# A decoder step on eight cores: the second tile's input projection woven into the first tile's delta rule

## The chip, the cores and the metric

The program runs on the 8 cores of one Trainium2 chip. Each core has a matrix engine (TensorE, PE in the rows), a vector engine (VectorE, DVE), an activation engine (ScalarE, ACT), GpSimd (POOL), and SyncE (SP), whose queue and GpSimd's issue the transfers. Every engine executes its own list of instructions in order and waits at semaphores. The metric is the device time of the slowest core, in microseconds. All cores run the same program on their own part of the batch.

## The reference, cut to what matters

One step of a 2-layer decoder: layer 0 mixes tokens by a gated delta rule, layer 1 by pooling, and a gated ConvFFN follows each. Per core: one prompt of 2048 tokens plus 16 meta tokens, and 16 sample sequences of 8 tokens. The part that the change moves is the head of layer 0:

```
h = rmsnorm(x, norm_mix[0])
proj = h @ w_in                                   # 1024 -> 4112: q, k, v (3072), z (1024), b, a (16)
q, k, v = silu(causal_dwconv(conv_prev, proj[..., :3072], conv_w))   # depthwise, width 4
q, k = l2norm(q) * 128**-0.5, l2norm(k)
beta = sigmoid(b);  g = -exp(A_log) * softplus(a + dt_bias)
o, S = gated_delta_rule(q, k, v, g, beta, S0)     # 8 heads of 128, chunked; S (128 x 128 per head) is carried
o = o * rsqrt(mean(o*o) + EPS) * norm_w * silu(z)
x = x + o @ w_out
```

In the delta rule each chunk needs the inverse of a unit triangular matrix per head, `T = (I + lower)^-1`. Then `v_new = T(v beta) - T(k beta exp(G)) S`, the output, and the new state S, which the next chunk needs.

## The kernel before, in words

**Tiles.** The tokens are cut into six tiles (`TILES`, L173): tile 0 has 272 columns, tiles 1 to 4 have 384, tile 5 has 256 and the 128 sample columns. A tile passes through these stages: load (transposes, norm), projection P, delta rule, output projection O, ConvFFN of layer 0 (U0, D0), pooling mixer, ConvFFN of layer 1 (U1, D1), output. Activations lie with channels on the partitions.

**Stages.** `woven` (L532) runs for each k three stages: A is O, U0 and D0 of tile k, with the load of tile k+2 among U0 and D0; B is the pooling mixer of tile k beside the projection of tile k+2; C is U1 and D1 of tile k. Into A and C the chunk steps of a later tile are woven: `weave` (L264) hands out so many steps of `side` per weight of `main`. Every engine has its own generators (`pe_...`, `act_...`, `dve_...`, `pool_...`, `sp_...`) and weaves them at the same places, so the order on each engine is fixed when the program is built.

**Before the first stage A.** Load and projection of tile 0; its decay factors (`pe_decay` and its kin, L1093 to L1217, parts 0 to 3); then the load of tile 1, 31 slots, woven with all 171 chunk steps of tile 0 (L554 on PE); then the projection of tile 1 alone (L555), then its last decay parts. Stage A of tile 0 carries the 189 chunk steps of tile 1.

**Projection.** 32 groups of 128 output channels (`PFC`: three q/k/v groups, then one z group). A group is 8 matmuls into a PSUM bank (L965). For a q/k/v group ScalarE copies the bank with the last tap's weight (L1003), VectorE adds the three other taps (L1049, called at L1037), and ScalarE takes the Silu of a channel group two earlier (L994). For a z group ScalarE's Silu reads the bank (L1008). VectorE's three taps stand in its order at the same slot as the group's matmuls. In the ConvFFN (`dve_up`, L1355) they stand one and two slots later. GpSimd squares q and k (L932) for the l2 norms.

**Chunk steps.** A chunk of 128 tokens has 61 steps: exponentials g and d, transposes k and v, products kq and kk, li, then the inverse by doubling, y, b and t at levels up to 7 for each half of the heads, and v, S, o for the state. One step is some matmuls on PE into one of two banks (`R_A`, banks 4 and 5), then one reader: VectorE for y (mask, L2115), ScalarE for b and t (copy, L2022). Tile 0 has one chunk of 16 tokens (38 steps) and two of 128.

**Weights.** 97 pieces stand in float32 in DRAM. They pass through a ring of 7 slots, `WS`. GpSimd's queue fetches a float32 piece and casts it (`pool_weight`, L704), SyncE's queue fetches a bfloat16 copy (`sp_weight`, L722) from `w16`. A piece is written to `w16` from the ring in one tile (`kept_in`), except the 16 pieces of the projection, which GpSimd's queue converts from DRAM to DRAM among tile 0's chunk steps (`pool_convert`, L719, issued at L2169). Pieces are fetched 6 ahead, each when the piece before has been used.

Of the kernel before, what the change touches and what calls it, by code (L numbers as in the profile page):

```python
# [95 lines left out]
NW = 7  # L96
# [96 lines left out]
def kept_in(p):  # L193

    return 0 if p < 16 else p % 3
# [109 lines left out]
class Program:  # L305
# [58 lines left out]
    def layout(self):  # L364
# [38 lines left out]
        b["QKVZ"] = A([128, 32, TW], BF16)  # L403
        self.within(r_small)
# [31 lines left out]
        b["stg"] = A([128, 3, D], F32)  # L436
        self.within(r_h)
# [54 lines left out]

    def build(self):
# [48 lines left out]
    def tensor(self, e):  # L542
# [23 lines left out]
    def scalar(self, e):  # L566
# [11 lines left out]
        weave((self.act_load(act, 1, s) for s in range(LOAD_SLOTS)), side[0], LOAD_SLOTS, len(self.sched[0]), 0, 0)  # L578
        for _ in self.act_proj(act, 1, None):
            pass  # L580
        self.act_decay(act, 1, 2)
        self.act_decay(act, 1, 3)
# [7 lines left out]
    def vector(self, e):  # L590
# [16 lines left out]
        weave((self.dve_load(dve, 1, s) for s in range(LOAD_SLOTS)), side[0], LOAD_SLOTS, len(self.sched[0]), 0, 0)  # L607
        for _ in self.dve_proj(dve, 1, None):
            pass
        self.dve_decay(dve, 1, 2)  # L610
# [9 lines left out]
    def gpsimd(self, e):  # L620
# [19 lines left out]
        weave((self.pool_load(pool, 1, s) for s in range(LOAD_SLOTS)), side[0], LOAD_SLOTS, len(self.sched[0]), 0, 0)  # L640
        for _ in self.pool_proj(pool, 1, None):
            pass
        self.pool_decay(pool, 1)
# [78 lines left out]
    def sp_weight(self, sp, n):  # L722
# [13 lines left out]
        if stage == "P":  # L736
            sp.wait_ge(S["cw"], W_BASE["M"])
        else:
            home = self.place[kept_in(p), stage, i]
            sp.wait_ge(S["ws%d" % (home % NW)], home)  # L740
# [28 lines left out]
    def sp_rows(self, sp, k):  # L769
        S, stg = self.S, self.b["stg"]  # L770
        if 1 <= k <= 2:
# [1543 lines left out]
```

## Time and profile before

| quantity | value |
|---|---|
| runs | 2396.11, 2398.94, 2574.8 us |
| median | 2398.94 us |
| the profiled execution's own time | 2394.06 us |
| its span on the slowest core | 2392.5 us |
| busy: PE, DVE, ACT, POOL | 82%, 67%, 50%, 37% |
| chain that ended last: PE, DVE, issue, ACT | 53%, 17%, 11%, 7% |

The table's shares are averages over the whole span. The stages differ much, so the rows below take the first 480 us in pieces.

### The profile page before, as it was taken

The page shows a single profiled execution, that of the slowest core. Times are in us where ns is not written, and L with a number is a line of the kernel's source. Part 1 is how long each engine was busy: PE and PEld are TensorE (multiplying, and loading weights), DVE is VectorE, ACT ScalarE, POOL GpSimd, SP SyncE. Part 2 cuts the span into 40 slices and gives each one's busy share as a digit, 9 for nine tenths or more (in the row PEclk, how much of TensorE's full clock was granted, in tenths as well). Part 3 has the DMA queues.
Part 4 walks back from the last instruction along what each step waited for, and adds up shares of the span by engine and source line. Part 5 has one row for each costly group of instructions (what it writes and reads, how often), then busy time and mean ns, then how long its engine had stood idle before and what let it go on. Part 6 is the DMA issues. An engine that isn't in the chain of part 4 may idle for free.

```text
span 2392.5 us, 47901 instructions; the slowest of 8 cores (2373.6 to 2392.5 us)
## 1 busy us (share of the span) xinstructions
PE 1964.9 (82%) x15242; PEld 1265.0 (53%) x15242; DVE 1608.7 (67%) x3084; ACT 1191.9 (50%) x2198; POOL 886.6 (37%) x1044
## 2 busy tenths in 40 slices
PE   6667777687888978988879998888999658898598
PEld 4444455545655645665545665545656334565265
DVE  5456666487557697667688577687586647484784
ACT  3345467346447447557357467347556133252152
POOL 4221333254424354423354323443232735322421
PEclk9677889989899999999999999999999689899598
DMA  9972766739997847886756743524544689846143
GB/s 186 132 90 80 159 112 114 156 101 175 177 216 160 202 129 154 181 221 162 195 141 178 187 161 114 160 98 143 159 153 148 131 153 255 269 139 183 37 136 124
DMA packets 153610, 369.08 MB, mean 154 GB/s; under 512 B 29026, under 2 KB 62818, under 8 KB 152801
## 3 DMA queue, kind: packets, MB, share of 16 engines
q1 hardware_dynamic: 109688, 267.34, 35.2%
q0 software_dynamic: 43680, 98.68, 28.1%
q8 instruction: 132, 2.16, 0.4%
q14 instruction: 110, 0.90, 0.2%
HBM read 406.90 MB, written 66.64 MB: 198 GB/s over the span
## 4 chain that ended last, share of the span: by engine, by line
PE 53%; DVE 17%; issue 11%; ACT 7%; DMA 5%; POOL 3%; SPq 2%; DVEq 0%; ACTq 0%; POOLq 0%
PE pb L1302 22%; PE pb L1422 12%; DVE arena L1049 7%; PE pb L1934 3%; DMA WS<-wts 2%; PE pb L1718 2%; PE pb L1311 2%; DVE U L865 2%; PE pb L1921 2%; ACT arena L2022 2%; PE pb L965 1%; PE pb L851 1%; DMA w<-WS 1%; SPq L743 1%; DVE arena L1565 1%
## 5 line engine op out<-in xcount | busy, mean ns | idle before, releaser
L1049 DVE SCALAR_TENSOR_TENSOR arena<-pb,vecs_sb,arena 128x384 f32<-128x384 f32 (+2 forms) x1488 | 819.6, 571 | 195.7 <-ACT arena L1332 111.5
L1302 PE MATMUL pb<-U,WS 128*128 128x386 bf16 (+1 forms) x4224 | 770.7, 327 | 42.8 <-DVE arena L1049 15.1
L1302 PEld LDWEIGHTS pb<-U,WS 128*128 128x128 bf16 x4224 | 400.6, 100 | 281.5 <-issue 75.4
L1332 ACT ACTIVATE arena<-pb,vecs_sb 128x384 f32<-128x384 f32 (+1 forms) x528 | 344.6, 656 | 349.4 <-PE pb L1302 312.4
L1403 POOL TENSOR_TENSOR arena<-arena 128x384 bf16<-128x384 f32 (+1 forms) x264 | 253.2, 960 | 483.8 <-ACT arena L1353 436.3
L1422 PE MATMUL pb<-arena,WS 128*128 128x384 bf16 (+1 forms) x2112 | 360.2, 322 | 17.5 <-DVE arena L1049 7.7
L2022 ACT ACTIVATE arena<-pb 128x512 bf16<-128x512 f32 (+1 forms) x461 | 257.0, 581 | 219.4 <-PE pb L1934 148.9
L965 PE MATMUL pb<-U,WS 128*128 128x387 bf16 (+3 forms) x1536 | 276.9, 334 | 46.7 <-DVE arena L1049 23.7
L1422 PEld LDWEIGHTS pb<-arena,WS 128*128 128x128 bf16 x2112 | 204.7, 99 | 131.1 <-issue 21.9
L2115 DVE TENSOR_TENSOR arena<-pb,msk 128x512 bf16<-128x512 f32 (+1 forms) x238 | 155.4, 670 | 127.6 <-PE pb L1921 127.1
L712 POOL DMA_DIRECT2D WS<-wts x182 | 105.0, 578 | 359.2 <-PE pb L1302 102.6
L965 PEld LDWEIGHTS pb<-U,WS 128*128 128x128 bf16 x1536 | 150.5, 101 | 161.4 <-issue 82.7
L837 POOL TENSOR_TENSOR sqF<-xT 128x384 bf16<-128x384 f32 (+1 forms) x120 | 99.1, 826 | 317.4 <-DVE xT L1452 185.5
L845 ACT ACTIVATE sqF<-xT 128x384 bf16<-128x384 f32 (+1 forms) x120 | 60.7, 506 | 285.5 <-DVE xT L1452 149.1
L1452 DVE TENSOR_TENSOR xT<-pb,xT 128x384 f32<-128x384 f32 (+1 forms) x96 | 51.6, 538 | 180.7 <-PE pb L1422 180.3
L1934 PE MATMUL pb<-arena 128*128 128x128 bf16 (+1 forms) x1472 | 139.3, 228 | 32.2 <-DVE arena L2115 15.9
L1934 PEld LDWEIGHTS pb<-arena 128*128 128x128 bf16 (+1 forms) x1472 | 104.8, 101 | 75.3 <-issue 53.1
L1353 ACT ACTIVATE arena<-arena 128x384 f32<-128x384 f32 (+1 forms) x264 | 131.7, 499 | 8.5 <-DVE arena L1049 6.7
L1525 POOL TENSOR_TENSOR arena<-arena 128x398 f32<-128x398 f32 (+8 forms) x120 | 101.4, 853 | 71.3 <-DVE U L1607 29.6
L994 ACT ACTIVATE arena<-arena 128x384 bf16<-128x384 f32 (+1 forms) x144 | 72.1, 505 | 83.0 <-DVE arena L1049 66.6
L1003 ACT ACTIVATE arena<-pb,vecs_sb 128x384 f32<-128x384 f32 (+1 forms) x144 | 80.3, 558 | 43.0 <-PE pb L965 42.1
L1921 PE MATMUL pb<-arena 128*128 128x128 bf16 (+1 forms) x808 | 76.7, 225 | 29.2 <-ACT arena L2022 19.3
(210 smaller groups left out, 2407.8 us busy)
## 6 DMA issues: line engine op xcount, KB each, us to landing
WS<-w SPq DMA_DIRECT2D x264, 512.0 KB, 4.3
WS<-wts POOLq DMA_DIRECT2D x120, 512.0 KB, 8.7
WS<-w SPq DMA_DIRECT2D x130, 352.0 KB, 4.0
w<-WS SPq DMA_DIRECT2D x48, 512.0 KB, 6.7
WS<-wts POOLq DMA_DIRECT2D x62, 352.0 KB, 6.2
w<-WS SPq DMA_DIRECT2D x32, 352.0 KB, 5.9
w<-wts POOLq DMA_DIRECT2D x17, 512.0 KB, 17.0
arena<-xp SPq DMA_DIRECT2D x15, 512.0 KB, 9.5
```

What stands on the lines that cost most here:

```text
L712: pool.e.dma_start(out=self.WS[:, n % NW, 0:c], in_=self.wts[W_BASE[stage] + i, :, 0:c]).then_inc(*self.S["wp%d" % (n % NW)].mark(n))
L965: i = pe.e.matmul(out, lhsT=w[:, kc, c0:c0 + 128], rhs=xn[:, kc, o:n + 3], start=(kc == 0), stop=(kc == 7))
L1049: i = dve.e.scalar_tensor_tensor(out=out[:, off:off + m], in0=pb[:, off + tap:off + tap + m], scalar=w, in1=out[:, off:off + m], op0=ALU.m ...
L1302: ins = pe.e.matmul(pb[:, 0:n + 2], lhsT=w[:, ab, kc, :], rhs=xn[:, kc, 0:n + 2], start=(kc == 0), stop=(kc == 7))
L1332: act.e.activation(out=b["t0"][s % 6][:, 0:n], in_=self.ring.of(k, sg, "up", s)[:, 2:2 + n], func=AF.Identity, bias=self.vcol(fcb, fc), sc ...
L1353: act.e.activation(out=b["sa"][i % 3][:, 0:n], in_=b["t0"][2 * i % 6][:, 0:n], func=AF.Silu).then_inc(*S["silu"].mark(k, sg, i))
L1403: pool.e.tensor_tensor(out=b["hT"][:, i, 0:n], in0=b["sa"][i % 3][:, 0:n], in1=b["t0"][(2 * i + 1) % 6][:, 0:n], op=ALU.mult).then_inc(*S[ ...
L1422: ins = pe.e.matmul(pb[:, 0:n], lhsT=w[:, j, :], rhs=b["hT"][:, i, 0:n], start=(i == 0), stop=(i == 21))
L1921: i = mm(p[0:L, sl(hh)], lhsT=v["LI"][0:L, sl(h)], rhs=idb if lev == 1 else B[0:L, sl(h)], start=True, stop=True)
L1934: i = mm(p[0:L, sl(hh)], lhsT=a[0:L, sl(h)], rhs=c[0:L, sl(h)], start=True, stop=True)
L2022: cp = lambda out, in_, sc=1.0: act.e.activation(out=out, in_=in_, func=AF.Copy, scale=sc)
L2115: tt(out=h3(out[0:L, cs], L), in0=h3(P()[0:L, 0:4 * L], L), in1=m, op=ALU.mult).then_inc(*mark(k, "A", j, "-" + name))
```

## The change

Tile 1's load and projection are one chain, `first`, into which the 171 chunk steps of tile 0 are woven by weight: 31 for the load, 448 for the projection. Since the steps read tile 0's q, k, v, z while tile 1's are written, tile 0's lie in a second place, `QKVZ0`: 22 channel groups in the third x tile, 10 in the third normed tile, which belong to tile 2 later. Tile 1's projection takes PSUM banks 0 to 3, the steps keep 4 to 7. Tile 1's decay factors move from the projection's end into the 8 groups of tile 0's output projection, and tile 1's chunk steps begin only behind these groups. The projection's pieces are fetched in float32 for tiles 0 and 1 and written to `w16` from the ring in tile 1; the 16 conversions are gone, the one of the mixer's piece stays. The rows of tile 2 are loaded after tile 1's norms have been summed, since GpSimd's squares of tile 1 (`sq1`) lie in their region. The edits on ScalarE, VectorE and GpSimd that are left out here repeat those on PE.

```
@@ kept_in
-    return 0 if p < 16 else p % 3
+    return 1 if p < 16 else p % 3
@@ layout
+        n0 = TILES[0].NT
+        x2 = self.xT[2].rearrange("p a b -> p (a b)").bitcast(BF16)
+        b["QKVZ0"] = (x2[:, 0:22 * n0].rearrange("p (a b) -> p a b", b=n0), self.Uf[2][:, 0:10 * n0].rearrange("p (a b) -> p a b", b=n0))
...
+        b["sq1"] = A([128, 16, TW], BF16)
@@ woven
-                    weave(main, side[j], self.TOTAL[stage], steps, 13 * (DECAY_T + 1) if pos == 0 and j > 1 else 0, 30)
+                    weave(main, side[j], self.TOTAL[stage], steps, (13 * (DECAY_T + 1) if j > 1 else 8 * self.W_O) if pos == 0 else 0, 30)
@@ tensor (scalar, vector and gpsimd alike)
-        weave((self.pe_load(pe, 1, s) for s in range(LOAD_SLOTS)), side[0], LOAD_SLOTS, len(self.sched[0]), 0, 0)
-        for _ in self.pe_proj(pe, 1, None):
-            pass
-        self.pe_decay(pe, 1, 2)
-        self.pe_decay(pe, 1, 3)
+        first = itertools.chain((self.pe_load(pe, 1, s) for s in range(LOAD_SLOTS)), self.pe_proj(pe, 1, None))
+        weave(first, side[0], LOAD_SLOTS + self.W_MIX, len(self.sched[0]), 0, 0)
@@ in_f32, kept
-        return k == 0 or i < NW - 1 and k == 1 if stage == "P" else k <= kept_in(W_BASE[stage] + i)
+        return k <= kept_in(W_BASE[stage] + i)
...
-        return stage != "P" and k == kept_in(W_BASE[stage] + i)
+        return k == kept_in(W_BASE[stage] + i)
@@ sp_rows
-        if 1 <= k <= 2:
-            sp.wait_ge(S["tr"], k - 1, "L", 7)
+        if k == 1:
+            sp.wait_ge(S["tr"], 0, "L", 7)
+        elif k == 2:
+            sp.wait_ge(S["zpe"], 1, "ss")
@@ pe_proj
+            ring = R_UP if k == 1 else R_P
...
-                if idx == 29:
+                if idx == 29 and k != 1:
                     self.pe_decay(pe, k, 1)
@@ act_proj
-            if k:
+            if k > 1:
                 act.wait_ge(S["cdve"], k - 1, "B", len(self.jobs[k - 1]) - 1, "-t")
@@ pe_pre (pool_pre, act_pre, dve_pre alike)
+            if k == 0 and dc in (0, 4, 7):
+                self.pe_decay(pe, 1, (0, 4, 7).index(dc) + 1)
@@ pool_chunk
-            if k == 0 and step % 7 == 6 and step // 7 < 17:
-                self.pool_convert(pool, (list(range(16)) + [W_BASE["M"]])[step // 7])
+            if k == 0 and step == 6:
+                self.pool_convert(pool, W_BASE["M"])
```

**TensorE, the inverse of tile 0's second chunk of 128.** Rows name the line, the operation, the tile written and read, and the shape; L1921 and L1934 (L1932 and L1945 in the changed file) are the steps y and b or t, four matmuls each. Before:

```order
L1921 MATMUL pb<-arena 128x128 x8
L1934 MATMUL pb<-arena 128x128 x16
L1921 MATMUL pb<-arena 128x128 x8
L1934 MATMUL pb<-arena 128x128 x8
L1940 MATMUL pb<-arena 128x128 x8
```

And in the changed kernel, at the same place in the chunk:

```order
L1945 MATMUL pb<-arena 128x128 x12
L1932 MATMUL pb<-arena 128x128 x8
L969 MATMUL pb<-U,WS 128x387 x8
L1945 MATMUL pb<-arena 128x128 x16
L1932 MATMUL pb<-arena 128x128 x4
L969 MATMUL pb<-U,WS 128x387 x8
```

A projection group of tile 1 (L969, L965 before) now stands behind every five steps, and cuts the six steps of a level at a different place each time.

**VectorE, the same chunk.** L2126 (L2115 before) is the mask of a step y, L1053 (L1049 before) a tap of the projection. Before, where only masks and, for this chunk, the norm of tile 1 (L865) stand in a row:

```order
L2115 TENSOR_TENSOR arena<-pb,msk 128x512 x4
L865 SCALAR_TENSOR_TENSOR U<-xT,vecs_sb,rsP 128x384
L2115 TENSOR_TENSOR arena<-pb,msk 128x512 x2
L865 SCALAR_TENSOR_TENSOR U<-xT,vecs_sb,rsP 128x384
L2115 TENSOR_TENSOR arena<-pb,msk 128x512 x2
```

And in the changed kernel:

```order
L2126 TENSOR_TENSOR arena<-pb,msk 128x512 x4
L1053 SCALAR_TENSOR_TENSOR arena<-pb,vecs_sb,arena 128x384 x3
L2126 TENSOR_TENSOR arena<-pb,msk 128x512 x3
L1053 SCALAR_TENSOR_TENSOR arena<-pb,vecs_sb,arena 128x384 x3
L2126 TENSOR_TENSOR arena<-pb,msk 128x512
```

Each q/k/v group puts three taps in front of the masks that follow, and the first of the three waits for ScalarE's copy of the group's bank.

**GpSimd, tile 0's chunks.** L2186, L2190 and L2197, L2201 are its shares of a chunk. Before, the conversions (L720) stand among them:

```order
L720 DMA w<-wts 16x16384 x3
L837 TENSOR_TENSOR sqF<-xT 128x384
L720 DMA w<-wts 16x16384
```

And in the changed kernel fetches into the ring (L714) and squares (L935) stand there:

```order
L2197 TENSOR_TENSOR arena<-arena,msk 128x1024
L714 DMA WS<-wts 128x2048
L935 TENSOR_TENSOR arena<-arena 128x384 x3
L714 DMA WS<-wts 128x2048 x2
L935 TENSOR_TENSOR arena<-arena 128x384 x3
```

Each fetch waits until TensorE has used the piece before it.

## Rows read from the trace of the kernel before

**Rows 1.** Busy us by stretch: length, PE, PEld, DVE, ACT, POOL, PEclk, DMA share, GB/s.

```profile
81.00:106.00 25.00, 17.23 (x202) 12.16 (x202) 8.81 (x20) 5.54 (x23) 8.79 (x16) 0.50 0.91 114
106.00:154.00 48.00, 34.40 (x291) 24.38 (x289) 21.09 (x31) 22.20 (x42) 14.15 (x15) 0.68 0.97 110
154.00:211.00 57.00, 33.73 (x278) 22.55 (x277) 32.91 (x42) 23.17 (x43) 9.49 (x6) 0.65 0.21 38
211.00:258.00 47.00, 45.64 (x323) 26.42 (x321) 39.62 (x66) 26.91 (x52) 16.53 (x22) 0.95 0.68 173
258.00:271.00 13.00, 3.34 (x19) 2.23 (x18) 5.60 (x17) 7.66 (x17) 2.44 (x11) 0.71 0.84 187
298.00:417.00 119.00, 87.73 (x844) 68.79 (x844) 73.31 (x137) 81.13 (x148) 42.83 (x52) 0.92 0.62 115
422.00:470.00 48.00, 38.85 (x389) 30.75 (x388) 19.64 (x37) 18.55 (x34) 12.36 (x16) 0.94 0.81 161
```

**Rows 2.** Timeline, one level of the inverse in tile 0's last chunk (start, us).

```profile
178.10 1.38 DVE L2115 TENSOR_TENSOR arena<-pb,msk 128x512 bf16<-128x512 f32 x2 [0.25 <-PE pb L1921]
...
179.62 2.71 ACT L2022 ACTIVATE arena<-pb 128x512 bf16<-128x512 f32 x4 [1.67 <-PE pb L1934]
...
182.48 1.38 DVE L2115 TENSOR_TENSOR arena<-pb,msk 128x512 bf16<-128x512 f32 x2 [2.47 <-PE pb L1921]
```

**Rows 3.** Chain of waits, the same chunk: start us, us, what.

```profile
198.44 0.61 ACT arena L2022
199.04 0.14 issue
```

**Rows 4.** Timeline of PE: the squares' sums, tile 1's decay matmuls, first and last output group.

```profile
255.60 1.34 PE L1106 MATMUL pb<-ones,arena 128*128 128x1 bf16 x48
...
264.48 0.59 PE L1114 MATMUL pb<-arena,cst 128*128 128x24 f32 x2 [4.87 <-DVE arena L1197]
...
270.29 0.40 PE L1126 MATMUL pb<-idb,arena 128*72 128x128 bf16 x2 [4.79 <-POOL arena L1168]
270.52 1.98 PE L1718 MATMUL pb<-U,WS 128*128 128x272 bf16 x8
...
290.47 1.09 PE L1718 MATMUL pb<-U,WS 128*128 128x272 bf16 x8
```

**Rows 5.** Timeline of PE, load of tile 0 and its first projection group.

```profile
16.64 6.71 PE L788 MATMUL pb<-cst,arena 128*128 128x128 f32 x24 [16.64 <-DMA arena<-xp]
27.04 3.27 PE L965 MATMUL pb<-U,WS 128*128 128x275 bf16 x8 [1.77 <-DVE U L865]
```

**Rows 6.** Timeline of PE: tile 2's projection; groups in a row.

```profile
529.40 4.16 PE L965 MATMUL pb<-U,WS 128*128 128x387 bf16 x24
```

**Rows 7.** Groups by shape, 0 to 420 us: busy us, mean ns, idle before.

```profile
L1049 DVE SCALAR_TENSOR_TENSOR arena<-pb,vecs_sb,arena 128x384 f32<-128x384 f32 x72 | 42.7, 615 | 8.2 <-ACT arena L1003 2.9 <-DVE arena L1049 0.5
L1003 ACT ACTIVATE arena<-pb,vecs_sb 128x384 f32<-128x384 f32 x24 | 13.8, 575 | 11.3 <-PE pb L965 11.0
L994 ACT ACTIVATE arena<-arena 128x384 bf16<-128x384 f32 x24 | 12.4, 520 | 10.2 <-DVE arena L1049 10.1
```

**Rows 8.** Timeline of PE: two groups of U0, and one chunk step among D0.

```profile
408.37 2.02 PE L1302 MATMUL pb<-U,WS 128*128 128x274 bf16 x8
...
411.39 1.10 PE L1302 MATMUL pb<-U,WS 128*128 128x274 bf16 x8
...
434.67 0.39 PE L1934 MATMUL pb<-arena 128*128 128x128 bf16 x4
```

**Rows 9.** Timeline of ACT among tile 1's chunk steps.

```profile
403.33 1.28 ACT L2042 ACT_TABLE_LOAD   x1
```

**Rows 10.** DMA issues, 0 to 420 us: count, KB each, median us to landing.

```profile
WS<-wts POOLq DMA_DIRECT2D x48, 512.0 KB, 10.8
w<-wts POOLq DMA_DIRECT2D x17, 512.0 KB, 17.0
...
w<-WS SPq DMA_DIRECT2D x8, 512.0 KB, 5.2
```

More of the change, by code:

```diff
@@ L436, in layout @@
         b["stg"] = A([128, 3, D], F32)
+        self.within(r_h)
+        b["sq1"] = A([128, 16, TW], BF16)
         self.within(r_h)
@@ L577, in scalar @@
         self.act_decay(act, 0, 3)
[L578 to L582, printed above, removed]
+        first = itertools.chain((self.act_load(act, 1, s) for s in range(LOAD_SLOTS)), self.act_proj(act, 1, None))
+        weave(first, side[0], LOAD_SLOTS + self.W_MIX, len(self.sched[0]), 0, 0)
         for k in range(NTL):
@@ L606, in vector @@
         self.dve_decay(dve, 0, 2)
[L607 to L610, printed above, removed]
+        first = itertools.chain((self.dve_load(dve, 1, s) for s in range(LOAD_SLOTS)), self.dve_proj(dve, 1, None))
+        weave(first, side[0], LOAD_SLOTS + self.W_MIX, len(self.sched[0]), 0, 0)
         for k in range(NTL):
@@ L639, in gpsimd @@
         self.pool_decay(pool, 0)
[L640 to L643, printed above, removed]
+        first = itertools.chain((self.pool_load(pool, 1, s) for s in range(LOAD_SLOTS)), self.pool_proj(pool, 1, None))
+        weave(first, side[0], LOAD_SLOTS + self.W_MIX, len(self.sched[0]), 0, 0)
         for k in range(NTL):
@@ L735, in sp_weight @@
         p = W_BASE[stage] + i
[L736 to L740, printed above, removed]
+        home = self.place[kept_in(p), stage, i]
+        sp.wait_ge(S["ws%d" % (home % NW)], home)
         self.piece_wait(sp, n - NW)
@@ L871, in pool_halo @@
             pool.wait_ge(S["xh"], k - 1, sg)
+        if k == 2 and sg == "P":
+            pool.wait_ge(S["cdve"], 0, "B", len(self.jobs[0]) - 1, "-t")
         if sg != "P":
@@ L993, in tail @@
             act.wait_ge(S["cv"], k, "P", c, "end")
-            act.e.activation(out=b["QKVZ"][:, c, 0:n], in_=b["t0"][c % 6][:, 0:n], func=AF.Silu).then_inc(*S["silu"].mark(k, "P", c))
+            act.e.activation(out=self.qkvz(k, c)[:, 0:n], in_=b["t0"][c % 6][:, 0:n], func=AF.Silu).then_inc(*S["silu"].mark(k, "P", c))
         done = 0
@@ L1007, in act_proj @@
                 else:
-                    act.e.activation(out=b["QKVZ"][:, fc, 0:n], in_=pb[:, 0:n], func=AF.Silu).then_inc(*S["z"].mark(k, fc))
+                    act.e.activation(out=self.qkvz(k, fc)[:, 0:n], in_=pb[:, 0:n], func=AF.Silu).then_inc(*S["z"].mark(k, fc))
                 if st.last and idx % 4 == 3:
@@ L1096, in pe_decay @@
         if part == 1:
-            pb = self.ring.take(pe, R_NM, (k, "lg"), S["zd"], k, "epsq")
+            pb = self.ring.take(pe, R_DECAY if k == 1 else R_NM, (k, "lg"), S["zd"], k, "epsq")
             pe.wait_ge(S["wba"], 0)
@@ L1703, in pool_pre @@
                     self.pool_sq(pool, k, "F0", dc - 2)
+            if k == 0 and dc == 5:
+                self.pool_decay(pool, 1)
             yield self.W_O
@@ L1734, in act_pre @@
                 self.act_sq(act, k, "F0", dc - 1)
+            if k == 0 and dc in (0, 4, 7):
+                self.act_decay(act, 1, (0, 4, 7).index(dc) + 1)
             yield self.W_O
@@ L1752, in dve_pre @@
                 self.dve_final_norm(dve, k - 1, dc)
+            if k == 0 and dc in (0, 2, 4):
+                self.dve_decay(dve, 1, dc // 2)
             yield self.W_O
@@ L2081, in dve_chunk @@
         S, b, st = self.S, self.b, TILES[k]
[L2082 removed]
+        ONT = self.U[k % 3]
         mark = S["cdve"].mark
```

31 lines of the change are left out of this document (17 added, 14 removed).

## The prediction, on record before the changed kernel ran

> **What bounds the kernel now.** The page's chain gives PE 53%, VectorE 17% and 11% issue as a mean over stages that differ. So I read busy time by stretch for the part that the change touches. A row of [rows 1] gives the stretch, its length, each engine's busy time, then granted clock and DMA share. Up to 211 us tile 0's chunk steps set the pace: PE is busy for 34 of 57 us with a clock of 0.65, the other engines less, so nobody is full. That is a chain of short steps. From 211 to 258 us the projection runs alone, PE 45.6 and VectorE 39.6 of 47. From 258 to 271 the decay factors wait on one another. Next I read one level of the chain in the timeline [rows 2]: two masks start at 178.10, four ScalarE reads at 179.62, the next masks at 182.48. Six steps take 4.38 us, 0.73 each. With 0.6 us in a reader and 0.14 us per hand-over [rows 3], this is two steps in flight in two banks; a third must wait until the first has been read.
>
> Hence 81 to 211 costs 130 us, the projection 47, the decay 12.5: 189.5 us before the first output group at 270.5 [rows 1, 4]. The change puts the middle 47 us into the first 130. What this is worth is not read from idle shares, since the work enters in-order queues among the chain's steps.
>
> **The load of tile 1.** It now carries only 11 of the small chunk's steps. Tile 0's load took 10.4 us from the first transposes to the first group for 272 columns [rows 5]; for 384 that makes 14.7. The stretch to 106 held the small chunk's 38 steps, 0.66 us each [rows 1]; eleven at about 0.5, since part lies beside, are 5. Sum **20 us**.
>
> **The projection among the steps.** 6 groups stand among the small chunk's other steps, 26 among the 133 of the two large ones, about one per five. PE does a group in 1.39 us at full clock (24 matmuls in 4.16, [rows 6]); at the clock of 0.9 that mixed stages get I take 1.5. Behind a q/k/v group ScalarE copies 0.58 and, if a Silu is ready, 0.52; VectorE then has three taps of 0.62 [rows 7], done 2.9 us after the group (0.14 + 0.58 + 0.14 + 2.06). Five steps by hand from these, with 0.39 us for a step's matmuls [rows 8] and 0.6 to 0.7 for its reader:
>
> - masks last among the five: ScalarE reads steps 1 and 2 by 2.44, the banks release step 5's matmuls at 3.24, the next group starts at 3.46. With the group's 1.5 the period is 4.96;
> - masks first: they stand behind the taps, 2.92 to 4.3, and the reads that need them follow. The next group starts at 5.24, period 6.74.
>
> The six ways in which a five cuts a six give 6.7 twice, 6.1, 5.4 and 5.0 twice: 5.8 on average. A z group has no taps and gives 4.3. Three to one, 5.45 us a group: 26 x 5.45 = **142 us**. For the 6 groups among small steps (readers of 0.2) the floor is VectorE's 2.9, the ceiling 5.0; I take 4: **24 us**.
>
> The method can be tried on a stretch that the trace has: D0 puts a group of 11 matmuls behind 3.4 steps, with no tap at its side. By hand 3.0 us a period; 48 us for 16 groups is 3.0 [rows 1].
>
> **What levels leave out.** The large chunks took 105 us (106 to 211) against 133 x 0.73 = 97: +8. Silu and Exp now alternate. By the order of functions about 12 table loads stand in the stretch, against four before (one at the projection, three in its decay); one is 1.28 us [rows 9]. Eight more are 10 us of ScalarE, half beside other work: +5. Together **13 us**. The Trainium skill ("ScalarE: Activation LUTs", What ACT_TABLE_LOAD costs) puts a switch at about 2.66 us with its drain and asks to batch by table set, which speaks against this weave; with that price the term would be some 6 us larger. The row shows a load of 1.28 us, and the sum goes by it.
>
> Sum: 20 + 24 + 142 + 13 = 199 us where 189.5 stood: **+9.5**. Moving 47 us into the chain thus buys nothing by my working: each group costs the chain about as much as it cost alone, 1.5 us of PE before the next step can start and 2.9 before the next mask.
>
> **Decay among the output groups.** The chain from the sums of squares (256.9) to the transposes (270.3) is 13.4 us, about 3 of them two last groups [rows 4]. It now starts 3 us into the 8 groups and ends near 13.5; PE waits there, for part 3 stands in its queue ahead of the norm's sums. The norm then takes about what it took from the last output group to U0, 290.5 to 298, less a chunk step: 6.5 [rows 4]. U0 can start after 20, where it took 27.5 (270.5 to 298) with 24 chunk steps: **-7.5**. GpSimd's splits there stand ahead of nothing late. If the eight groups did not cover the chain at all, it would be +3.
>
> **Denser steps behind.** 183 of tile 1's 189 steps now share U0 and D0, 165 before. U0 ran 44 groups in 119 us and D0 16 in 48 [rows 1], 2.7 and 3.0 us a group with 2.4 and 3.4 steps. 12 more steps in U0 at 0.65 are +8, 6 in D0 at 0.7 +4: **+12**. Free if banks stood idle (0), 0.95 each at most (+17).
>
> **Weights and queues.** 16 conversions go, 10 more float32 fetches and 16 writes from the ring come; 10 bfloat16 fetches go. Before, 16 conversions ran at a DMA share of 0.91 to 0.97 over 73 us, 4.3 us each [rows 1, 10]. Fetches at that price and writes at 2 to 5 us need 100 to 150 us of the projection's 166, six pieces ahead: hidden, **0**. SyncE now waits for tile 1's sums before tile 2's rows; only O's first write is queued behind, and the rows have 17 us to land: 0. Fetches in GpSimd's queue wait for a group ahead of its chunk shares (2.1 to 2.4 us each); inside the 13.
>
> **Sum.** +9.5 - 7.5 + 12 = **+14 us** on the profiled execution's 2394: 2408. The median lies 5 us above it, so **2413 us**. 2% is 48 us, about what a measurement of this kernel tells from no change.
>
> **Rivals.**
> - **Groups hide as in D0.** There a group adds 0.5 us to its steps. If VectorE's taps cost the chain only 0.3 more, 26 x (3.7 + 0.8) + 6 x 3.3 = 137 in place of 166: total -15, **2384**. For it: VectorE is busy 63 of the 130 us [rows 1]. Against: its taps wait for the group's copy, in D0 they had none. Chance 0.22.
> - **The two regimes overlap fully.** The steps keep their 130 us: 59.5 saved, 4.5 given back: **2344**. VectorE's sum is 63 and 44 for 72 taps of 0.615 us [rows 7], 107 of 130, so no engine forbids it; two banks and in-order queues do. The Trainium skill ("Perfetto Trace Analysis", Optimization Strategy) advises to interleave regimes with different contended engines, as this change does. Chance 0.05.
> - **Slower: TensorE stays at its low level.** Steps alone had 0.50 to 0.68, mixed stages 0.92 [rows 1]. One group per five steps lies between none and one per 2.4 (U0). A U0 group took 2.02 us at the low level, 1.10 at the high one [rows 8]. Low throughout makes a group 2.7 instead of 1.5 and adds 0.4 in two steps: 1.65 x 32 = +53, **2466**. It decides if the stretch's clock stays under about 0.6. Chance 0.10.
> - **The pieces come late, so the weave waits for transfers.** If writes cost 5.2 each and fetches 5, 163 us fill the projection's time: +10 to +20, **2430**; PE would then wait for ring slots, as the change's cover for its weights would not do what it says. Chance 0.08.
>
> **How the numbers follow.** The forecast, chance 0.55, has the median 2413; its own bounds are 4.9 to 6.0 us a group (-14, +14), density 0 to 0.95 (-12, +5), decay (+10): 2390 to 2440. The range reaches the first and last rival: 2373 to 2448. Outside remain full overlap and most of the low clock. Faster by over 2% 0.05, slower by over 2% 0.10, within 0.85.
>
> **What would show it.** The first output group of tile 0 at 270 to 290 us; a period near 5.5 us per projection group between 125 and 270; in it VectorE's masks waiting behind taps, and taps behind ScalarE's copy; clock 0.75 to 0.95; U0 starting 20 us behind the first output group; U0 near 127 us. Wrong would be me if the groups stood 4.4 us apart (then the taps cost nothing), if the clock were at 0.6 or less, or if TensorE waited for WS.

## The result and the profile after

The changed kernel takes 2448.43 us (median of 4 runs, 2446.39 to 2453.56) against 2396.11 for the kernel before (three of 4 runs, 2395.62 to 2398.94): ratio 1.0217, 95% interval 1.0199 to 1.0235. It is 52 us slower. Times and ratios here and below leave out the runs in which the cores of one die had a lower granted clock than those of the other and the time was longer, as the 2574.8 us of the kernel before. The forecast was 2413 us in a range of 2373 to 2448, "within 2%" with a chance of 0.85: the time lies just outside the range, on the side that had 0.10.

Where the time went is read from five landmarks on TensorE, for each core; the table has medians of the eight cores of one profiled execution of each kernel, in us. O, U0, D0 and P2 are the first matmul of tile 0's output groups, of its ConvFFN (up and down) and of tile 2's projection.

| | before | after | forecast of the difference |
|---|---|---|---|
| start of O | 269.8 | 301.0 (+31.2) | +9.5 |
| O to U0 | 25.4 | 27.7 (+2.3) | -7.5 |
| U0 to D0 | 126.1 | 136.9 (+10.8) | +8 |
| D0 to P2 | 56.2 | 62.1 (+5.9) | +4 |
| start of P2 | 477.6 | 527.3 (+49.7) | +14 |

Nearly the whole loss is there when tile 2's projection starts. In what follows, "the stretch" is the way from tile 1's first projection group (99.7 us) to O, 201.7 us after. The changed kernel by stretch, columns as in [rows 1], the slowest core:

```profile
83.00:101.00 18.00, 12.00 (x97) 8.96 (x96) 8.76 (x16) 5.76 (x15) 5.32 (x9) 0.59 1.05 197
101.00:147.00 46.00, 31.68 (x231) 16.93 (x231) 20.52 (x41) 18.68 (x40) 8.69 (x10) 0.61 0.41 105
147.00:211.00 64.00, 40.09 (x315) 26.18 (x314) 29.91 (x48) 25.10 (x48) 16.86 (x18) 0.79 0.36 86
...
258.00:304.00 46.00, 26.03 (x183) 16.10 (x183) 18.70 (x29) 20.31 (x37) 4.15 (x5) 0.76 0.27 46
304.00:333.00 29.00, 17.82 (x180) 13.62 (x179) 7.04 (x20) 7.10 (x20) 8.43 (x20) 0.68 0.76 167
333.00:468.00 135.00, 94.18 (x910) 72.44 (x908) 83.52 (x151) 83.23 (x153) 47.09 (x55) 0.89 0.56 103
468.00:523.00 55.00, 40.33 (x421) 32.26 (x422) 29.58 (x46) 21.32 (x39) 17.46 (x19) 0.97 0.72 141
```

From 101 to 304 no engine is near full: VectorE has 93 us of 203, ScalarE 86, TensorE 125 at a clock of 0.74. So two kinds of work were put together and the sum is a chain again. Two periods from the timeline of the same core show it (start, us, [idle before <- releaser]; L969 is the projection group, L1007 ScalarE's copy, L1053 the taps, L2126 a mask, L1945 the step that needs it):

```profile
251.99 1.49 PE L969 MATMUL pb<-U,WS 128*128 128x387 bf16 x8
253.58 0.58 ACT L1007 ACTIVATE arena<-pb,vecs_sb 128x384 f32<-128x384 f32 x1 [1.48 <-PE pb L969]
254.26 2.06 DVE L1053 SCALAR_TENSOR_TENSOR arena<-pb,vecs_sb,arena 128x384 f32<-128x384 f32 x3 [1.32 <-ACT arena L1007]
256.24 0.68 DVE L2126 TENSOR_TENSOR arena<-pb,msk 128x512 bf16<-128x512 f32 x1
257.07 1.01 PE L1945 MATMUL pb<-arena 128*128 128x128 bf16 x8 [3.14 <-DVE arena L2126]
258.87 2.79 PE L969 MATMUL pb<-U,WS 128*128 128x387 bf16 x8
261.76 0.58 ACT L1007 ACTIVATE arena<-pb,vecs_sb 128x384 f32<-128x384 f32 x1 [1.99 <-PE pb L969]
262.44 2.06 DVE L1053 SCALAR_TENSOR_TENSOR arena<-pb,vecs_sb,arena 128x384 f32<-128x384 f32 x3 [5.52 <-ACT arena L1007]
264.42 1.28 DVE L2126 TENSOR_TENSOR arena<-pb,msk 128x512 bf16<-128x512 f32 x2
265.25 0.38 PE L1945 MATMUL pb<-arena 128*128 128x128 bf16 x4 [2.73 <-DVE arena L2126]
```

Group, copy, taps, mask, step: one after another, and TensorE stands still for 3 us at the end. The first group took 1.49 us, TensorE's level of 2.4 GHz, and its period is 6.88 us; the second took 2.79, at 1.2 GHz, and its period (to 266.85) is 7.98. Of the 32 groups of this core 12 ran at the high level, 16 at or near the low one, 4 in between; together 69.9 us, where 32 at the high level are 48.

The longest waits of 101 to 303 us, in total, number, longest. The first is GpSimd waiting for TensorE to use a piece of the ring; TensorE itself never waited for a piece.

```profile
POOL WS L714 <- PE pb L969: 122.0, 14, 14.6
DVE arena L1053 <- ACT arena L1007: 70.0, 24, 5.5
ACT arena L1007 <- PE pb L969: 50.6, 22, 6.0
```

VectorE sat idle for 70 us, 2.9 for each of the 24 tapped groups, in front of taps whose input was not there, with masks queued behind.

### The profile page after: what moved, and what is told of

It reads as the page before. It is cut to its first block, busy times and chain, and to the rows that moved or that the text cites. A ratio compares the mean times of both kernels' runs of the same rounds, so it can differ in the third digit from the quotient of the medians.

```text
span 2447.2 us, 47950 instructions; the slowest of 8 cores (2436.6 to 2447.2 us)
## 1 busy us (share of the span) xinstructions
PE 1968.7 (80%) x15242; PEld 1262.2 (52%) x15242; DVE 1607.7 (66%) x3084; ACT 1201.7 (49%) x2206; POOL 883.0 (36%) x1038
## 4 chain that ended last, share of the span: by engine, by line
PE 53%; DVE 17%; issue 11%; ACT 8%; DMA 6%; POOL 4%; SPq 1%; DVEq 0%; ACTq 0%; POOLq 0%
PE pb L1306 22%; PE pb L1426 11%; DVE arena L1053 7%; PE pb L969 3%; PE pb L1945 3%; DMA WS<-wts 2%; DVE U L866 2%; PE pb L1315 2%; DMA w<-WS 2%; PE pb L1724 2%; PE pb L1932 2%; PE pb L852 1%; ACT arena L2033 1%; POOL arena L1529 1%; DVE arena L1569 1%
## 5 line engine op out<-in xcount | busy, mean ns | idle before, releaser
L1053 DVE SCALAR_TENSOR_TENSOR arena<-pb,vecs_sb,arena 128x384 f32<-128x384 f32 (+2 forms) x1488 | 820.9, 571 | 254.1 <-ACT arena L1336 103.7
L1306 PE MATMUL pb<-U,WS 128*128 128x386 bf16 (+1 forms) x4224 | 767.5, 326 | 46.5 <-DVE arena L1053 16.7
L1426 PE MATMUL pb<-arena,WS 128*128 128x384 bf16 (+1 forms) x2112 | 360.1, 321 | 20.2 <-POOL arena L1407 8.1
L969 PE MATMUL pb<-U,WS 128*128 128x387 bf16 (+3 forms) x1536 | 300.4, 349 | 40.7 <-DVE arena L1053 25.6
L714 POOL DMA_DIRECT2D WS<-wts x192 | 110.6, 577 | 496.1 <-PE pb L969 181.0
L969 PEld LDWEIGHTS pb<-U,WS 128*128 128x128 bf16 x1536 | 154.7, 105 | 160.7 <-issue 90.5
L2126 DVE TENSOR_TENSOR arena<-pb,msk 128x512 bf16<-128x512 f32 (+1 forms) x238 | 154.8, 669 | 118.9 <-PE pb L1932 118.4
L838 POOL TENSOR_TENSOR sqF<-xT 128x384 bf16<-128x384 f32 (+1 forms) x120 | 98.7, 823 | 317.8 <-DVE xT L1456 184.8
L1945 PE MATMUL pb<-arena 128*128 128x128 bf16 (+1 forms) x1472 | 135.9, 225 | 49.2 <-DVE arena L2126 31.8
L1945 PEld LDWEIGHTS pb<-arena 128*128 128x128 bf16 (+1 forms) x1472 | 103.8, 100 | 91.7 <-issue 70.2
L1007 ACT ACTIVATE arena<-pb,vecs_sb 128x384 f32<-128x384 f32 (+1 forms) x144 | 80.4, 558 | 81.0 <-PE pb L969 80.3
L1932 PE MATMUL pb<-arena 128*128 128x128 bf16 (+1 forms) x808 | 74.6, 222 | 33.1 <-ACT arena L2033 18.9
L852 PE MATMUL pb<-sqF,ones_m 128*128 128x384 bf16 (+1 forms) x240 | 72.2, 371 | 27.3 <-POOL sqF L838 22.0
```

Source lines behind the costliest of these rows:

```text
L969: i = pe.e.matmul(out, lhsT=w[:, kc, c0:c0 + 128], rhs=xn[:, kc, o:n + 3], start=(kc == 0), stop=(kc == 7))
L1053: i = dve.e.scalar_tensor_tensor(out=out[:, off:off + m], in0=pb[:, off + tap:off + tap + m], scalar=w, in1=out[:, off:off + m], op0=ALU.m ...
L1306: ins = pe.e.matmul(pb[:, 0:n + 2], lhsT=w[:, ab, kc, :], rhs=xn[:, kc, 0:n + 2], start=(kc == 0), stop=(kc == 7))
L1426: ins = pe.e.matmul(pb[:, 0:n], lhsT=w[:, j, :], rhs=b["hT"][:, i, 0:n], start=(i == 0), stop=(i == 21))
L1932: i = mm(p[0:L, sl(hh)], lhsT=v["LI"][0:L, sl(h)], rhs=idb if lev == 1 else B[0:L, sl(h)], start=True, stop=True)
L1945: i = mm(p[0:L, sl(hh)], lhsT=a[0:L, sl(h)], rhs=c[0:L, sl(h)], start=True, stop=True)
```

## The experiments

Ratios are to the kernel before on the same chip, landmarks medians of eight cores as above. The experiments ran on three chips, on which the kernel before takes 2399, 2388 to 2389 and 2399 us. Landmarks are compared across them, and differ a little by this alone: tile 1's first projection group stands at 211.8 us in e1_alone and at 209.3 in e3_alone_late, whose order is the same up to there.

### The taps one slot later

```
-            if real and fc < 24:                       # taps of this slot's group
+            if real and k == 1:                        # taps of the group before
+                if idx and PFC[idx - 1] < 24:
+                    self.dve_taps(dve, k, PFC[idx - 1], (2, 1, 0))
```

> VectorE's three taps of a projection group of tile 1 stand one slot later (behind the next group's slot), everything else as in the change. Theory A (late taps): the taps wait for the group of their own slot and for ScalarE's copy, and the masks of the chunk steps wait behind them, so the chain pays group and copy; the wait L1053 <- ACT L1007 (70 us in 24 waits) falls below 15 us, the stretch from the first projection group to the first output group shrinks from 202.6 us by about 1 us per tapped group, 20 to 25 us, and the time is about 2425 us. Theory B (low clock): TensorE's groups at 2.75 us instead of 1.5 set the period; the order of VectorE gives under 5 us, 2444 to 2449.

Ratio 1.0090 (1.0060 to 1.0119), 2419.5 us. The stretch fell from 201.7 to 166.7 us, 35 and not 20 to 25: theory A in its direction, more than it said. Below, the slowest core (its stretch of 163 us is the shortest of the eight) by stretch and the timeline of one period:

```profile
101.00:264.00 163.00, 104.20 (x925) 66.44 (x925) 92.75 (x151) 85.56 (x159) 41.25 (x42) 0.88 0.42 91
```

```profile
217.20 1.49 PE L969 MATMUL pb<-U,WS 128*128 128x387 bf16 x8
...
217.46 2.05 DVE L1061 SCALAR_TENSOR_TENSOR arena<-pb,vecs_sb,arena 128x384 f32<-128x384 f32 x3
...
221.39 1.43 DVE L2134 TENSOR_TENSOR arena<-pb,msk 128x512 bf16<-128x512 f32 x2 [1.89 <-PE pb L1940]
...
221.86 1.47 PE L969 MATMUL pb<-U,WS 128*128 128x384 bf16 x8
```

The taps now run beside the group, with no wait ahead (the wait for ScalarE's copy, 70 us, is no longer among the stretch's waits), and the period is 4.66. The instructions are the same, yet TensorE's busy time fell from 125 to 104 us and its clock rose from 0.74 to 0.88: 24 groups at the high level now, 6 at the low one. So of the 40 us that the stretches of the two slowest cores are apart (203 and 163), 21 are busy time of TensorE and 19 its idle time. The shorter chain also brought the clock; neither theory had both. How much of the gain the clock is worth is estimated below, from the next run.

### The taps of the same slot, but short

```
+    def dve_tap_narrow(self, dve, st, H, tap, w, pb, out):
+        return dve.e.scalar_tensor_tensor(out=out[:, 0:8], in0=pb[:, tap:tap + 8], ...)
```

> The change, with VectorE's three taps of tile 1's projection on 8 columns instead of 384 (most of tile 1's convolution is left out), in the same places and with the same waits. Place theory (the masks pay because the taps wait for their own slot's group and copy; VectorE is held there whatever the taps take): the wait of L1053 for ScalarE stays over 50 us and the stretch from the first projection group to the first output group stays over 180 us of 202. Length theory (they pay the 2.06 us that three taps take): the stretch falls by 24 times about 1.6 us to 165 us or less, as far as in e1_lag.

The kernel leaves out most of tile 1's convolution. The stretch is 180.1 us (176.6 to 188.9 among the cores), where the place theory wanted over 180 and the length theory 165 or less. The wait stays as it was:

```profile
DVE arena L1050 <- ACT arena L1007: 70.2, 24, 5.3
```

With 27.5 us of taps gone, VectorE busy for 66 us of 182 and not 93 of 203, the stretch is 22 us shorter. With the full taps in another place it was 35 us shorter. The place weighs more than the length, though the length counts too, so the length theory is not empty: the truth lies nearer to the place, but not at it. The one timed run (2444.63 us, ratio 1.019) does not show the 22 us. On its slowest core the way from tile 3's projection to the end is 18 us longer than in the change; why is open, and the argument rests on the stretch alone.

This run also tells what the clock is worth by itself. Its eight cores run the same program with the same waits, yet at 14 places of the order the projection group runs at the high level on some cores and at the low one on others. There the period is 1.03 us longer at the low level, on average; at 7 such places of e1_lag it is 1.05. And the stretch follows the groups' time. Core 5 has the shortest stretch (176.7 us) and core 1 the longest (189.0); L969 alone on core 5, then on core 1 (length, PE, PEld, PEclk, DMA share, GB/s):

```profile
95.00:289.00 194.00, 61.95 (x256) 27.85 (x256) 0.81 0.39 88
```

```profile
95.00:289.00 194.00, 76.69 (x256) 32.15 (x256) 0.69 0.36 77
```

That is 12.3 us of stretch for 14.7 of group time; a line through all eight cores gives 0.9 us for 1. In e1_lag the groups take 59.5 us (median of the cores), in the change 70.3. By this 0.9, as an estimate, some 10 of the 35 us are the clock and the rest is the place of the taps.

### The three taps apart

```
+                    for tap, w in ((2, 4), (1, 5), (0, 0)):
+                        self.dve_taps(dve, k, PFC[idx - 1], (tap,))
+                        if w:
+                            yield w          # chunk steps come in here
```

> As e1_lag, and the three taps stand apart, chunk steps between them, so that a mask waits for one tap of 0.62 us and not for 2.06. Theory A: 10 to 15 us more than e1_lag, about 2412 us. Theory B: no more than e1_lag within 4 us. A third possibility: the taps that are spread delay more masks than they free, then it is slower than e1_lag by 5 us or more.

Ratio 1.0044 (1.0018 to 1.0071), 2409.15 us; the stretch is 161.1 us, 5.6 less than with the taps together. More than nothing, less than the 10 to 15 of theory A.

### The group run twice

```
-                for kc in range(8):
+                for kc in list(range(8)) * (2 if k == 1 else 1):
```

> The change, with the eight matmuls of every projection group of tile 1 run twice into the same bank (same result). Clock theory: the denser work holds TensorE at its high level, the mean matmul of L969 falls from 349 ns towards 190 in this stretch, and 256 more matmuls make the stretch under 20 us longer than 202 us. Rival (the clock does not follow the work, or costs nothing): at 1.5 us per group the stretch is 48 us longer, 250 us, and at 2.75 it is 88 longer.

The stretch is 243.3 us, 41.6 longer; the time is 2484.47 us in one run, against 2387.97 for the kernel before beside it. The slowest core, first all of TensorE by stretch, then L969 alone:

```profile
99.00:340.00 241.00, 163.80 (x1185) 97.27 (x1181) 93.44 (x152) 85.57 (x159) 41.36 (x42) 0.86 0.28 61
```

```profile
99.00:340.00 241.00, 116.61 (x512) 57.72 (x512) 0.86 0.28 61
```

The clock was higher with more work: 0.86 instead of 0.74, and eight matmuls take 1.82 us (116.61/64) where they took 2.18 (69.91/32). But 512 matmuls at the price of the change's 256 would be 140, so the higher clock gave back 23 us and the added matmuls took 47 of busy time. The clock theory was right on the clock and wrong on what it buys; the time was near the rival's 48.

### The group cut, copies and taps behind it

```
+            for kc in range(8):
+                ...                          # the matmul
+                if kc in P1_CUT:             # {1: 4, 3: 3, 5: 4}; in e3_half {3: 7}; in e3_whole {}
+                    yield P1_CUT[kc]         # chunk steps come in here
```

The three kernels below also have two more slots in the weave (34, so 4.7 steps a group and not 5) and the late rows of the next section, which come behind the stretch.

> e1_spread and e1_late together, and TensorE's projection group is cut into four pieces of two matmuls with chunk steps between them; ScalarE's copy stands one slot behind the group, VectorE's taps two, each Silu a slot behind its taps. Theory A (what stands whole in an in-order queue is paid by the chain): the group's 1.5 us go into pauses of 0.5 us that the two banks leave, the stretch from the first projection group to the first output group is 135 to 145 us against 161 in e1_spread, the clock 0.85 or more, U0 20 us behind the first output group; time about 2385 us. Rival (readers and hand-overs of the two banks set the pace, the group is already beside them): 155 to 161 us, time about 2402.

> e2_split with TensorE's projection group in one piece again, ScalarE's copy and VectorE's taps one and two slots behind it as there. If the cut of the group is what e2_split gained on e1_spread, the stretch from the first projection group to the first output group is 155 to 161 us again instead of 144; if the later copy and Silu gained it, 142 to 148.

> e2_split with the group cut into two pieces of four matmuls instead of four of two. In e2_split the group's matmuls were busy 75 us against 57 in e1_spread, at a clock of 0.78. If larger pieces bring the clock back and still fit the pauses, the stretch is 136 to 142 us; if the length of a piece decides, 147 to 153.

| group in | stretch | one piece, high level | ratio |
|---|---|---|---|
| 1 piece, e1_spread | 161.1 | 1.49 | 1.0044 |
| 1 piece, copy and taps later (e3_whole) | 154.1 (146.9 to 158.0) | 1.49 | 0.9993 (2387.71 us), one run |
| 4 pieces of two (e2_split) | 144.2 | 0.49 | 0.9943 (0.9896 to 0.9989) |
| 2 pieces of four (e3_half) | 137.9 | 0.83 | 0.9934 (2373.48 us), one run |

Theory A held for e2_split in the stretch: 144 us is in its range; its clock of 0.85 or more did not come, it was 0.78. The gain of 17 us on e1_spread has two parts, what e3_whole has too (161.1 to 154.1, 7 us: the later copy, Silu and taps, with the two more slots) and the cut (154.1 to 144.2, 10 us). The split between them is rough, as the cores of e3_whole are 11 us apart; its median lay just under the range in which the cut had it all. e3_half came out inside its 136 to 142. One piece of e3_half, then one of e2_split, by the timeline, each with the step behind it:

```profile
194.55 0.82 PE L1044 MATMUL pb<-U,WS 128*128 128x387 bf16 x4
195.21 0.38 PE L2024 MATMUL pb<-arena 128*128 128x128 bf16 x4
```

```profile
167.52 0.49 PE L1044 MATMUL pb<-U,WS 128*128 128x387 bf16 x2
167.86 0.39 PE L2011 MATMUL pb<-arena 128*128 128x128 bf16 x4
```

By their rows four pieces of two are 1.96 us, two of four 1.66, one of eight 1.49. That is no price of the cut: the step behind a piece starts before the piece's row ends. It starts 0.34 us behind the start of two matmuls, 0.66 behind four, and in the change 1.33 behind eight (251.99 to 253.32), 0.17 us a matmul each time. So at the high level the cut costs TensorE nothing that these rows show, and the whole group gave the longest stretch, as it holds the chain's next step. Why two pieces beat four by 6 us is not shown by a run of its own; the granted clock was 0.87 with two and 0.78 with four. The slowest core of e1_spread, e2_split and e3_half, 161 to 137 us:

```profile
101.00:262.00 161.00, 106.54 (x925) 67.58 (x925) 90.38 (x151) 85.32 (x159) 41.30 (x42) 0.85 0.42 92
```

```profile
96.00:241.00 145.00, 114.10 (x932) 62.74 (x932) 92.24 (x154) 84.73 (x159) 41.23 (x42) 0.78 0.50 106
```

```profile
95.00:232.00 137.00, 101.10 (x929) 63.23 (x927) 90.53 (x153) 83.73 (x159) 41.29 (x42) 0.87 0.55 112
```

### The rows of tile 2 behind the output projection's pieces

```
-            if k + 2 < NTL:
+            if k + 2 < NTL and k:            # k == 0: called in sp_pre, after piece 3 of O
                 self.sp_rows(sp, k + 2)
```

> SyncE issues the rows of tile 2 (with their wait for tile 1's sums) after its writes and fetches of the output projection's pieces instead of before them. Theory C (SyncE's wait holds the ring): GpSimd's fetch at L714 no longer waits 9.2 us for a write, its squares are not held, and U0 starts about 9 us sooner behind the first output group, 21 us instead of 29.7; time about 2440 us. Rival: the transfers at a DMA share of 1.0 there are the limit, so U0 starts as late as before, and the time is 2446 to 2450.

The mechanism is in the timeline of the change. SPq is SyncE's queue: L777 the rows, L732 the ring's writes to `w16`; L714 GpSimd's fetch, L838 its squares, L852 their sums on TensorE:

```profile
307.72 2.27 SPq L777 DMA_DIRECT2D arena<-xp  x3
...
310.08 16.62 SPq L732 DMA_DIRECT2D w<-WS  x3
...
325.99 0.59 POOL L714 DMA_DIRECT2D WS<-wts  x1 [9.24 <-DMA w<-WS]
326.61 1.24 POOL L838 TENSOR_TENSOR sqF<-xT 128x272 bf16<-128x272 f32 x2
327.40 0.39 PE L852 MATMUL pb<-sqF,ones_m 128*128 128x272 bf16 x1 [10.83 <-POOL sqF L838]
```

SyncE waited for tile 1's sums (307.6), only then issued the writes, and GpSimd's fetch of a slot that a write still reads waited 9.24 us, with the squares of the norm behind it. In e1_late the same fetch goes without that wait:

```profile
315.24 0.59 POOL L714 DMA_DIRECT2D WS<-wts  x1 [0.27 <-issue]
315.85 1.24 POOL L838 TENSOR_TENSOR sqF<-xT 128x272 bf16<-128x272 f32 x2
```

O to U0 fell from 27.7 (23.5 to 30.1 among the cores) to 20.2 us on every core, which is the forecast's 20 and about theory C's 21. The time hardly moved: ratio 1.0201 (1.0177 to 1.0226), not distinguishable from the change. P2 started 4.9 us sooner, so 2.6 of the 7.5 had gone by then (O 1.2 later, U0 0.9 longer), and the spans' median is 2.9 us less.

### The projection alone again, the rest kept

```
-        weave(first, side[0], LOAD_SLOTS + self.W_MIX, len(self.sched[0]), 0, 0)
+        weave((self.pe_load(pe, 1, s) for s in range(LOAD_SLOTS)), side[0], LOAD_SLOTS, ...)
+        for _ in self.pe_proj(pe, 1, None):
+            pass
```

> Tile 1's load is woven with all 171 chunk steps as in the kernel before, and its projection follows alone; all else of the change is kept (q, k, v, z of tile 0 in their second place, banks 0 to 3, decay among the output groups, tile 1's steps behind them, weights kept in tile 1). Theory D (the weave itself costs the time): first output group at about 260 us, U0 30 us later, U0 and D0 as long as in the change; about 2405 us. Rival (the other parts cost it): 2425 us or more.

> e1_alone, with the rows of tile 2 issued behind the output projection's pieces as in e1_late. Theory C (the 36.8 us from the first output group to U0 were SyncE's wait, with the ring's writes behind it): 20 to 23 us, and the time about 13 us under e1_alone. Rival (the float32 fetches and writes, or the decay chain, are not covered when the projection takes only 54 us): over 30 us.

e1_alone: ratio 1.0103 (1.0074 to 1.0132), 2424.75 us, at the rival's edge and not theory D's 2405. O begins at 265.9, but O to U0 takes 36.8 us. With the rows later, that is 26.3, the time 2405.96 in one run (ratio to the 2389.3 beside it 1.007) and P2 begins at 488.6 instead of 500.9. So SyncE's wait cost more where the projection was shorter (10.5 us here, 7.5 in the change); 26.3 is between the two expectations. Theory D's number is not reached even so: it put the time some 7 us above the kernel before, and it is 17 above. Against e1_late (P2 at 522.4) the weave itself costs 33.8 us; with SyncE's wait in both kernels (527.3 and 500.9) it is 26.4.

### Density and weights, each alone in the kernel before

```
e2_dens: -  13 * (DECAY_T + 1) if pos == 0 and j > 1 else 0
         +  (13 * (DECAY_T + 1) if j > 1 else 8 * self.W_O) if pos == 0 else 0
e2_wts:  -  return 0 if p < 16 else p % 3        (kept_in; no pool_convert of pieces 0 to 15)
         +  return 1 if p < 16 else p % 3
```

> The kernel before with one edit: tile 1's chunk steps begin behind the eight output groups of tile 0, as in the change. Density theory: U0 takes 136 instead of 125.5 us and D0 62 instead of 56, which is all that these stages gained in the change, while the way from the first output group to U0 shrinks by 6 to 8 us from 25.4. Rival (U0 and D0 are longer for another reason, such as writes to w16 or the third x tile): U0 stays within 2 us of 125.5.

> The kernel before with the change's weights alone: the projection's pieces are fetched in float32 for tiles 0 and 1 and written to w16 from the ring in tile 1, the 16 conversions are gone. Theory: hidden in the change, where the projection takes 200 us, but not here, where it takes 47 us alone: 16 fetches and 16 writes need over 60 us, so the stretch from the projection's first group to U0 grows from 85 to 95 us or more, as in e1_alone (91.5). Rival: the transfers cost nothing even here, 85 us, and what e1_alone lost comes from the decay among the output groups.

e2_dens: O to U0 15.2 (25.4 before), U0 135.4 (126.1), D0 65.0 (56.2). The U0 of the change is thus the price of its density; D0's is somewhat larger here, and O to U0 shrank by 10.2 us where 6 to 8 were expected. The slowest core:

```profile
269.00:284.00 15.00, 13.85 (x104) 10.12 (x105) 5.57 (x11) 4.48 (x11) 7.13 (x11) 0.84 0.85 130
284.00:420.00 136.00, 93.75 (x913) 72.49 (x911) 84.56 (x153) 84.61 (x155) 47.59 (x56) 0.89 0.59 110
```

Before, 24 steps stand between O and U0; here 5 do, and 19 have moved. Beside the output groups these 19 cost 10.2 us (25.4 - 15.2), 0.54 each; among the full slots of U0 and D0 they cost 18.1, 0.95 each. P2 came 6.8 us later.

e2_wts: from projection to U0 86.8 us against 85.1, P2 2.9 us later. The theory (95 or more) fell: up to there the weights are nearly free even where the projection takes 60 us. Most of what e1_alone had too much of came from SyncE's wait. The single timed runs say more than the landmark: 2400.41 us for e2_dens and 2397.27 for e2_wts are 12 and 9 us above the 2387.97 of the kernel before beside them. What the rest is, behind P2, was not followed.

### The decay factors at the projection's end, and both remedies

```
+            if idx in (30, 34, 37):          # 7 slots of weight 8 follow the 32 groups
+                self.pe_decay(pe, 1, (30, 34, 37).index(idx) + 1)
...
+        self.second = {nm: A([128, 3, 8], F32) for nm in ("fd", "eG", "rinv", "gt", "epsq")}
```

> e2_split, and tile 1's decay factors come at the projection's end among tile 0's last chunk steps (five small tables have a second copy for tile 1), so that tile 1's chunk steps begin with the output groups as in the kernel before. Density theory: the stretch to the first output group is 2 to 4 us longer than in e2_split, the output groups to U0 take 25 us as before (21), U0 126 (135.5) and D0 56 (63.4); tile 2's projection begins 10 to 12 us sooner, time about 2367 us. Rival (U0 and D0 stay long, as something else fills them): no gain on 2377.7 or a loss of the 4 us.

> e3_tail with the projection group in two pieces of four matmuls, as in e3_half. If the two add up: 138 us from the first projection group plus 8 for the decay's places, 146 to the first output group, 25, 128 and 54.5 behind; tile 2's projection begins 6 us sooner than in e3_tail, time about 2372 us, faster than the kernel before by 0.7%. Rival: e3_half's gain does not carry over once 29 steps stand behind the last group (fewer steps per group): 2378 or more.

e3_tail: ratio 0.9953 (0.9935 to 0.9970). O to U0 25.3, U0 128.3, D0 54.5, near the density theory's 25, 126 and 56. But the stretch is 152.6, 8.4 longer than e2_split's and not 2 to 4, and of the 5.4 us that P2 came sooner nothing is left in the time: the ratios of the two kernels do not differ, as the rival had it. The way from tile 3's projection to the end took 1564 us against 1558; what does that stays open.

e4_best has the pieces of four as well: ratio 0.9932 (0.9913 to 0.9950). The stretch is 145.9, P2 at 447.2 against 454.1, as expected; 0.7% faster than the kernel before, as expected as a ratio. It is 2.8% faster than the change, by the two ratios. But e3_half alone had 0.9934 in its one run, so the moved decay factors again bring nothing in the time; from tile 3's projection to the end it is 1568 us here and 1558 in e3_half. The slowest core, the stretch, O to U0, U0 and D0:

```profile
96.00:242.00 146.00, 104.43 (x1013) 66.39 (x1014) 95.61 (x165) 86.24 (x169) 42.88 (x52) 0.87 0.61 124
242.00:267.00 25.00, 19.77 (x190) 14.84 (x187) 14.06 (x24) 8.99 (x18) 11.52 (x12) 0.91 0.48 89
267.00:395.00 128.00, 93.57 (x868) 71.54 (x868) 79.89 (x149) 81.91 (x151) 46.77 (x55) 0.90 0.61 112
395.00:449.00 54.00, 39.55 (x397) 31.07 (x396) 24.80 (x43) 21.40 (x40) 12.94 (x18) 0.94 0.81 166
```

## Why the prediction was wrong, step by step

- **Load, 20 us.** Right: tile 1's first projection group stands at 101.1 us on the profiled core.
- **26 groups and what levels leave out, 142 + 13 us.** Failed, by size. From 134.3 us to O they took 169.5, a group every 6.5 us (134.31 to 290.53 for 24 periods) and not 5.45. The mechanism was the one written down: masks behind taps, taps behind the copy. One period with the group at TensorE's high level is 6.88 us, where the working has 6.74 for "masks first". What it mis-sized is the group: 1.5 us "at the clock of 0.9 that mixed stages get", while the clock was 0.74 and a group 2.18 us on average. That is 22 us over 32 groups. By the 0.9 of e4_narrow's cores some 20 of them reach the stretch, as an estimate, of the 24 by which it was missed; the other 4 are not assigned. The clock was taken from U0 and D0 [rows 1], whose taps stand one and two slots behind their group or are not there at all; the order of e1_lag, with the same instructions, does have 0.88 and a period of 5.27 (126.28 to 252.76 us for 24). That its period is so near the forecast's 5.45 is chance: its taps do not wait for their copy, and the forecast's do.
- **6 groups among small steps, 24 us.** Failed: 33.2 us. They stood at or near the low level to the last one (clock 0.56 from 101 to 134 us), 2.7 us each and not 1.5; part of the 22 above.
- **Table loads.** Right: 11 stand between the load of tile 1 and O, where 4 stood, and about 12 were forecast; a load was 1.28 us as in [rows 9]. The next activation starts 0.01 us behind it: 135.09 + 1.28, then 136.38. By this trace the drain that the Trainium skill adds ("ScalarE: Activation LUTs", What ACT_TABLE_LOAD costs, 2.66 us for a switch) is not on ScalarE's path here.

```profile
135.09 1.28 ACT L2053 ACT_TABLE_LOAD   x1
136.38 1.08 ACT L2053 ACTIVATE arena<-pb 128x512 f32<-128x512 f32 x2
```

- **Decay among the output groups, -7.5.** Failed: O to U0 took 27.7 us and not 20 (27.5 for the kernel before took 298 us, the start of a stretch in [rows 1], for the start of U0; its first matmul stands at 295.8, so it is 25.4, and the term should have been -5.4). The chain of the decay was early (its last split ends at 316.8, 13 us behind O, where 13.5 were worked out). The step that failed is "only O's first write is queued behind": the wait of SyncE's queue held the ring's writes, they held GpSimd's fetch, and that held the norm's squares. e1_late gives exactly the 20.2.
- **Denser steps, +12.** Right in kind, 16.7 in size, at the forecast's own upper bound of 17; e2_dens shows it alone. The price per moved step was 0.95 us there and not 0.65 to 0.7, and the steps were cheaper (0.54) where they stood.
- **Weights, 0.** Right within 3 us at the start of P2 (e2_wts); the one timed run is 9 us longer.
- **The rivals.** "TensorE stays at its low level" named the cause and 2466 us, where 2448 were measured, but let it decide only under a clock of 0.6. It was no switch for the whole stretch: half of the groups ran low, at 0.74, and that half was enough. By its own price of 1.65 us a group, 16 low groups are 26 us. Not separate from it is the order of the taps, since moving them brought most of the high level back. The Trainium skill says that performance may be improved by interleaving regimes with different contended engines ("Perfetto Trace Analysis", Optimization Strategy). Here that was a loss of 34 us in the order of the change and a gain of 37 in that of e3_half (P2 at 451.8 against 488.6 in e3_alone_late): what differs between them is where the engines' ordered lists wait, not which engine is contended.

By the differences of pairs of runs, the start of P2 comes apart into weave 33.8, density 6.8, SyncE's wait 4.9 and weights 2.9, together 48.4 of 49.7. The pairs depend on their order, since the weave is 26.4 while SyncE's wait is there, and they span the three chips.

What stays open: how much of the 35 us of e1_lag is the clock by itself beyond the estimate of 10. No run was built to change the clock and leave the waits; the estimate rests on cores of e4_narrow that differed in it, where idle time and clock may also act on each other, and e2_double raised the clock only with more work. Open too is what takes the gain of e3_tail back behind tile 3's projection.

## What to carry to other kernels

When work of one kind is woven into a chain of another, its instructions must not stand where their input is still being made: each consumer belongs one slot behind its producer, on every engine, and a block that holds TensorE for longer than the chain's pause belongs in two pieces. Price woven TensorE work at both levels of its clock unless a row of a like order shows which one it gets. Before a wait is added to a DMA queue, follow what is queued behind it to the third engine: here rows, writes, fetch, squares, norm.

## What the runs showed of the hardware that was not expected

- The same instructions in the stretch had TensorE at a granted clock of 0.74 or 0.88, depending on the order of VectorE's alone; a matmul of 128 x 387 in a group was 0.19 us at the one level and 0.35 at the other (1.49 and 2.79 for eight).
- With every group run twice the clock was 0.86 and not 0.74, and the stretch 41.6 us longer for 256 more matmuls, less than their 47 us of busy time.
- In one program, cores at different granted clocks show what the clock costs: 12.3 us of stretch for 14.7 us more of group time, at 0.69 and not 0.81 (e4_narrow).
- The row of a piece of matmuls is about 0.16 us longer than the time until the next matmul starts (0.49 and 0.34 us for two, 0.82 and 0.66 for four, 1.49 and 1.33 for eight), so rows of pieces do not add up.
